# Two attentions taken by pairs of heads, one head on each half of TensorE's array

**Profile.** The page is one execution under the profiler, slowest core; times in us unless marked ns, Lnnn a source line. Parts: engine busy times, 40 slices in busy tenths (PEclk is TensorE's granted clock), DMA queues, the critical chain, the costliest instruction groups (busy, mean ns, idle before and its releaser), DMA issues.

```text
span 1501.3 us, 24484 instructions
## 1 busy us (share of the span) xinstructions
PE 1392.7 (93%) x10375; PEld 1056.3 (70%) x10375; DVE 711.7 (47%) x1161; ACT 507.9 (34%) x833; POOL 172.2 (11%) x76
## 2 busy tenths in 40 slices
PE   4998997999999999799998887899999999999995
PEld 3998997974789999698986876863444444444432
DVE  5764666445266576668985436441212212212113
ACT  2532333544343343356454122321222222222213
POOL 0000000000000000285880015500000000000000
PEclk8999999999999999999996997999999999999998
DMA  9755354239955545202506023307999999999993
GB/s 360 322 186 194 127 181 157 57 121 427 425 232 183 203 149 194 84 21 75 195 8 252 3 106 150 144 34 298 425 424 427 423 426 424 427 425 426 423 426 120
DMA packets 37506, 363.40 MB, mean 242 GB/s; under 512 B 5027, under 2 KB 6179, under 8 KB 8740
## 3 DMA queue, kind: packets, MB, share of 16 engines
q1 hardware_dynamic: 36692, 359.55, 59.7%
q0 software_dynamic: 720, 2.46, 0.8%
HBM read 359.30 MB, written 2.69 MB: 241 GB/s over the span
## 4 chain that ended last, share of the span: by engine, by line
PE 81%; DVE 12%; ACT 2%; POOL 2%; issue 2%; DMA 0%; DVEq 0%; SPq 0%; ACTq 0%
PE banks L1061 15%; PE banks L595 12%; PE banks L597 12%; PE banks L596 12%; PE banks L1086 8%; PE banks L1021 4%; PE banks L1012 4%; PE banks L728 2%; POOL slot_lo L532 2%; PE banks L573 2%; PE banks L677 2%; PE banks L864 1%; PE banks L651 1%; PE banks L634 1%; PE banks L584 1%
## 5 line engine op out<-in xcount | busy, mean ns | idle before, releaser
L595 PE MATMUL banks<-h_hi,gu_hi 128*128 128x256 f32 x704 | 200.8, 285 | 5.1 <-issue 5.1
L597 PE MATMUL banks<-h_hi,slot_lo 128*128 128x256 f32 x704 | 200.3, 285 | 0.8 <-issue 0.8
L596 PE MATMUL banks<-h_lo,gu_hi 128*128 128x256 f32 x704 | 200.3, 285 | 0.0
L595 PEld LDWEIGHTS banks<-h_hi,gu_hi 128*128 128x128 f32 x704 | 136.2, 193 | 5.5 <-issue 5.3
L597 PEld LDWEIGHTS banks<-h_hi,slot_lo 128*128 128x128 f32 x704 | 136.1, 193 | 1.0 <-issue 1.0
L596 PEld LDWEIGHTS banks<-h_lo,gu_hi 128*128 128x128 f32 x704 | 136.1, 193 | 0.1
L1941 DVE TENSOR_TENSOR out_lo<-banks,out_hi 128x512 fp32r<-128x512 f32 x64 | 44.3, 692 | 190.4 <-ACT out_hi L1424 190.4
L597 PE MATMUL banks<-slot_lo,slot_lo 128*128 128x256 f32 x416 | 119.1, 286 | 0.0
L1086 PE MATMUL banks<-ring,scr 128*64 128x512 f32 x512 | 116.9, 599 | 1.9 <-ACT scr L1418 1.9
L1061 PE MATMUL banks<-ring,scr 128*64 128x512 f32 x512 | 112.6, 593 | 0.0
L1061 PE MATMUL banks<-ring 128*64 128x512 f32 x512 | 112.6, 592 | 0.0
(11 more groups left out here) (406 smaller groups left out, 3135.5 us busy)
## 6 DMA issues: line engine op xcount, KB each, us to landing
ring<-ws SPq DMA_DIRECT2D x93, 1536.0 KB, 8.2
ring<-experts SPq DMA_DIRECT2D x64, 2048.0 KB, 10.0
ring<-experts SPq DMA_DIRECT2D x64, 1024.0 KB, 10.2
ring<-experts SPq DMA_DIRECT2D x1, 3072.0 KB, 10.8
scr<-bias_line POOLq DMA_DIRECT2D x4, 512.0 KB, 8.1
bias_line<-scr SPq DMA_DIRECT2D x1, 1536.0 KB
x<-xT SPq DMA_DIRECT2D x1, 1024.0 KB, 4.9
scr<-pool_w SPq DMA_DIRECT2D x1, 1024.0 KB, 8.0
```

The costliest lines, as they stand in the source:

```text
L595: nc.tensor.matmul(out, hi, move_hi, start=start, stop=False, skip_group_check=True)
L596: nc.tensor.matmul(out, hi, move_lo, start=False, stop=False, skip_group_check=True)
L597: return nc.tensor.matmul(out, lo, move_hi, start=False, stop=stop, skip_group_check=True)
```

**Starting point.**

| what | value |
|---|---|
| median of 3 runs | 1501.69 us (1495.86 to 1506.38) |
| profiled execution: time, span | 1502.99 us, 1501.3 us |
| granted clock, mean | 0.967 |
| busy: PE, VectorE, ScalarE | 93%, 47%, 34% of the span |
| DMA over the span | 363.40 MB, mean 242 GB/s |
| first attention, first score to output projection | 326.5 to 383.5 us |
| second attention, first score to the turns behind it | 796.4 to 826.9 us |

**Task.**

```python
# block 1: 16 heads, 256 tokens, causal, with a bias by distance
logits = jnp.einsum('bqhd,bqkhd->bqhk', q, k) * HEAD_DIM ** -0.5 + bias
p = jax.nn.softmax(where(causal, logits, -inf), axis=-1)
o = jnp.einsum('bqhk,bqkhd->bqhd', p, v)
x = x + o @ w_o[j]

# block 2: modulation of a vector c (its product is computed beside the attention of block 1)
mod = (jax.nn.silu(c) @ ada_w + ada_b)            # 1024 x 6144 weights

# block 2: 8 heads; every query keeps its 64 best keys by an index score
logits = einsum('bqhd,bqkhd->bqhk', qb, kg) * ATTN_HEAD_DIM ** -0.5 + bias
p = jax.nn.softmax(where(valid, logits, -inf), axis=-1)
attn = einsum('bqhk,bqkhd->bqhd', p, vg)
```

**Patch.** Both attentions go by pairs of heads. For each pair, the two heads' score matmuls alternate between the rows 0-63 and 64-127 of the array, and the two heads' value matmuls between its columns 0-63 and 64-127. VectorE's scaling, masks and maxima and ScalarE's copies of the turned weights take both heads in one instruction; the exponentials and the divisions stay one for each head and block. TensorE's order of a step is now: scores of the next pair, values of two pairs back, modulation, turns of the last pair. There are two buffers of pairs of weights in the first attention, three in the second, and one pair of turned weights. ScalarE's copy of the last output stands ahead of the copy of the turned weights.

```diff
@@ -216,8 +216,11 @@
         slot_lo = [rounded(f"slot_lo{q}", ring_at + 4 * SLOT * q, SLOT) for q in range(RING)]
 
         hq = sq
-        ex, pts = view(2048, 3, 384), view(3200, 2, 384)
-        nmax, rsum, rrec = small[:, 2:8], small[:, 8:14], small[:, 14:20]
+        def by_pair(a):
+            return a.rearrange("p (b h s) -> p b h s", h=2, s=384)
+
+        ex, pts = by_pair(view(2048, 4 * 384)), view(3584, 2, 384)
+        nmax, rsum, rrec1, rrec2 = (small[:, lo:lo + 8].rearrange("p (b h s) -> p b h s", b=2, h=2) for lo in (2, 10, 40, 20))
         q1, k1, v1, bias1 = view(4352, KC, T), view(6400, KC, T), view(8448, TB, D), view(10496, HEADS_1, T)
 
 
@@ -260,7 +263,7 @@
         bias2, mask2 = spare(4608, HEADS_2, T), spare(11776, 384)
         relu_i, iwT = view(2048, 8, T), view(4096, T)
         work, top8 = view(14128, 384), view(14512, 2, 8)
-        ex2, pts2 = spare(8704, 3, 384), spare(9856, 2, 384)
+        ex2, pts2 = by_pair(spare(8704, 6 * 384)), spare(12288, 2, 384)
 
         zs = spare(0, ZR, T)
         r_t, k_t, v_t, lo_t = zs[:, 0:4, :], zs[:, 4:8, :], zs[:, 8:12, :], zs[:, 12:14, :]
@@ -625,31 +628,49 @@
 
             def attention(heads, n0, qT, kT, v, ex, pts, o_banks, between=None):
 
-                for j in range(heads + 3):
-                    if j < heads:
-                        r, b = j % 2 * HEAD, B[j % 2]
-                        if n0 + j >= 2:
-                            pe.wait_ge(s_used, n0 + j - 1)
-                        lo = slice(r, r + HEAD)
-                        nc.tensor.matmul(b[:, 0:T], qT[lo, j // 2, P:T], kT[lo, j // 2, :], start=True, stop=True)
-                        nc.tensor.matmul(b[:, T:T + P], qT[lo, j // 2, 0:P], kT[lo, j // 2, 0:P], start=True, stop=True).then_inc(s_ready, 1)
-                    if 2 <= j <= heads + 1:
-                        a = j - 2
-                        pe.wait_ge(p_ready, n0 + a + 1)
-                        b, e = B[2 + a % 2], ex[:, a % 3, :]
+                def rows(p):
+                    return slice(p * HEAD, (p + 1) * HEAD)
+
+                def scores(j):
+                    if n0 + j:
+                        pe.wait_ge(s_used, n0 + j)
+                    for p in range(2):
+                        nc.tensor.matmul(B[p][:, 0:T], qT[rows(p), j, P:T], kT[rows(p), j, :], start=True, stop=True)
+                    for p in range(2):
+                        mm = nc.tensor.matmul(B[p][:, T:T + P], qT[rows(p), j, 0:P], kT[rows(p), j, 0:P], start=True, stop=True)
+                    mm.then_inc(s_ready, 1)
+
+                def turn(a):
+                    pe.wait_ge(p_ready, n0 + a + 1)
+                    for p in range(2):
                         for d, s in ((0, T), (P, 0), (2 * P, P)):
-                            mm = nc.tensor.transpose(b[:, d:d + P], e[:, s:s + P], ident)
-                        mm.then_inc(pt_ready, 1)
-                    if between is not None and j < heads:
+                            mm = nc.tensor.transpose(B[2 + p][:, d:d + P], ex[:, a % buffers, p, s:s + P], ident)
+                    mm.then_inc(pt_ready, 1)
+
+                def values(a):
+                    b = o_banks[a % len(o_banks)]
+                    pe.wait_ge(pts_ready, n0 + a + 1)
+                    if a >= len(o_banks):
+                        pe.wait_ge(o_copied, n0 + a - len(o_banks) + 1)
+                    head = [slice((2 * a + p) * HEAD, (2 * a + p + 1) * HEAD) for p in range(2)]
+                    for p in range(2):
+                        nc.tensor.matmul(b[rows(p), 0:T], v[:, 0, head[p]], pts[:, p, 0:T], start=True, stop=False, skip_group_check=True)
+                    for p in range(2):
+                        mm = nc.tensor.matmul(b[rows(p), P:T], v[:, 1, head[p]], pts[:, p, T:T + P], start=False, stop=True, skip_group_check=True)
+                    mm.then_inc(o_ready, 1)
+
+                pairs = heads // 2
+                buffers = ex.shape[1]
+                scores(0)
+                for j in range(pairs + 2):
+                    if j + 1 < pairs:
+                        scores(j + 1)
+                    if j >= 2:
+                        values(j - 2)
+                    if between is not None and j < pairs:
                         between(j)
-                    if j >= 3:
-                        a = j - 3
-                        pe.wait_ge(pts_ready, n0 + a + 1)
-                        r, b, pt = a % 2 * HEAD, o_banks[a // 2 % len(o_banks)], pts[:, a % 2, :]
-                        if a % 2 == 0 and (n0 + a) // 2 >= len(o_banks):
-                            pe.wait_ge(o_copied, (n0 + a) // 2 - len(o_banks) + 1)
-                        nc.tensor.matmul(b[r:r + HEAD, 0:T], v[:, 0, a * HEAD:(a + 1) * HEAD], pt[:, 0:T], start=True, stop=False, skip_group_check=True)
-                        nc.tensor.matmul(b[r:r + HEAD, P:T], v[:, 1, a * HEAD:(a + 1) * HEAD], pt[:, T:T + P], start=False, stop=True, skip_group_check=True).then_inc(o_ready, 1)
+                    if 1 <= j <= pairs:
+                        turn(j - 1)
 
 
             pe.wait_ge(ones_ready, 1)
@@ -678,10 +699,9 @@
                                           skip_group_check=True, tile_position=(0, r))
                 mm.then_inc(w_used, 1)
 
-            def two_modulations(head):
-                if head % 2:
-                    modulation(head - 1)
-                    modulation(head)
+            def two_modulations(j):
+                modulation(2 * j)
+                modulation(2 * j + 1)
 
 
             pe.wait_ge(const_loaded, 16)
@@ -817,7 +837,7 @@
 
             low_rank(6, slice(0, 128), 1, ATTN_W)
             pe.wait_ge(bonus_used, 1)
-            attention(HEADS_2, HEADS_1, q2, k2, v2, ex2, pts2, B[4:6])
+            attention(HEADS_2, HEADS_1 // 2, q2, k2, v2, ex2, pts2, B[4:6])
 
 
             pe.wait_ge(o_copied, (HEADS_1 + HEADS_2) // 2)
@@ -1166,23 +1186,25 @@
                 nc.scalar.activation(dst, PROJ_BANKS[u % 3][:, 0:n], func).then_inc(proj_used, 1)
 
             def attention(heads, n0, oT, ex, pts, o_banks):
-                for j in range(heads + 3):
-                    if j < heads:
+                for j in range(heads // 2 + 1):
+                    if j < heads // 2:
                         act.wait_ge(max_ready, n0 + j + 1)
-                        e, k = ex[:, j % 3, :], 2 * (j % 3)
-                        nc.scalar.activation(e[:, 0:T], e[:, 0:T], ACT.Exp, bias=nmax[:, k:k + 1], accum_out=rsum[:, k:k + 1])
-                        nc.scalar.activation(e[:, T:T + P], e[:, T:T + P], ACT.Exp, bias=nmax[:, k + 1:k + 2], accum_out=rsum[:, k + 1:k + 2]).then_inc(exp_ready, 1)
-                    if 2 <= j <= heads + 1:
-                        a = j - 2
+                        for p in range(2):
+                            for b, cols in ((0, slice(0, T)), (1, slice(T, T + P))):
+                                e = ex[:, j % ex.shape[1], p, cols]
+                                ins = nc.scalar.activation(e, e, ACT.Exp, bias=nmax[:, j % 2, b, p:p + 1], accum_out=rsum[:, j % 2, b, p:p + 1])
+                        ins.then_inc(exp_ready, 1)
+                    if j >= 1:
+                        a = j - 1
                         act.wait_ge(pt_ready, n0 + a + 1)
 
-                        if a >= 2:
-                            act.wait_ge(o_ready, n0 + a - 1)
-                        nc.scalar.activation(pts[:, a % 2, :], B[2 + a % 2][:, 0:384], ACT.Copy).then_inc(pts_ready, 1)
-                    if j >= 3 and j % 2 == 0:
-                        a = (j - 3) // 2
-                        act.wait_ge(o_ready, n0 + 2 * a + 2)
-                        nc.scalar.activation(oT[:, a, :], o_banks[a % len(o_banks)][:, 0:T], ACT.Copy).then_inc(o_copied, 1)
+                        if a:
+                            act.wait_ge(o_ready, n0 + a)
+                            nc.scalar.activation(oT[:, a - 1, :], o_banks[(a - 1) % len(o_banks)][:, 0:T], ACT.Copy).then_inc(o_copied, 1)
+                        nc.scalar.activation(pts, banks[:, 2:4, 0:384], ACT.Copy).then_inc(pts_ready, 1)
+                a = heads // 2 - 1
+                act.wait_ge(o_ready, n0 + a + 1)
+                nc.scalar.activation(oT[:, a, :], o_banks[a % len(o_banks)][:, 0:T], ACT.Copy).then_inc(o_copied, 1)
 
             act.wait_ge(ones_ready, 1)
             load_table(ACT.Sqrt)
@@ -1325,7 +1347,7 @@
             act.wait_ge(lora_out, 3)
             act.wait_ge(tilde_ready, 1)
             nc.scalar.activation(b6, banks[:, 6:8, :].rearrange("p a (b t) -> p (a b) t", b=2), ACT.Copy)
-            attention(HEADS_2, HEADS_1, o2, ex2, pts2, B[4:6])
+            attention(HEADS_2, HEADS_1 // 2, o2, ex2, pts2, B[4:6])
 
             def pair_bank(b0):
                 return banks[:, b0:b0 + 2, :].rearrange("p a (b t) -> p (a b) t", t=CH)
@@ -1516,29 +1538,32 @@
                     xb = x[:, 2 * b:2 * b + 2, :]
```

(42 more changed lines are left out.)

**Effect.** The edit hardly moved the run time (-0.46%).

The median after is 1490.57 us (1486.04 to 1494.61, 11 runs), before 1495.86 us in the same comparisons (1493.11 to 1506.38, 11 runs). The ratio, worked out over all these runs, is 0.9954 with a 95% interval of 0.9936 to 0.9972: the kernel is faster by about 6.9 us, 0.5%. The two medians alone lie 5.3 us apart. The profiled execution after took 1494.61 us, with a span of 1492.7 us.

A forecast was written before the change was run, and what follows sets the result against it. The prediction took weight transfers to bound the first attention and, after the change, VectorE the second. Its terms, +1.7 - 4.4 + 2 = -0.7 us, gave 1501 us, range 1494 to 1510.

The forecast's parts named there:

- the time that VectorE's pace would give it: Second attention: VectorE sets the pace, about 4.5 us a pair instead of 7.8, ending 4.4 us earlier.
- a loss of 2 us in the 192 turns behind it: Behind the second attention: with TensorE less busy, the 192 turns begin at half clock, giving about 2 us back.
- the weight transfers pace the first attention: First attention: two 1.5 MB transfers at 425 GB/s take 7.4 us; the last modulation cannot end before 379.04.
- the waits behind the last modulation cost 1.7 us: First attention's end: 4.46 us up to the output projection becomes about 6.1 us, so the stage loses 1.7 us.
- this loss reaches the end: First attention's 1.7 us loss enters the total in full: +1.7 - 4.4 + 2 = -0.7 us.
- The 2.6 us a head: Second attention: VectorE's cost of one head, from its being busy 3.35 us in 5.
- the 0.7 us saved: Second attention, per pair: five VectorE operations take two heads at once, each saving a fixed part of 0.14 us.
- The forecast's end of 822.5 us: Second attention: start at 797.7, tail of about 6 us after the third pair, end near 822.5 instead of 826.9.
- the pauses in the first attention might drop the clock there, for 20 us: First attention: gaps over 2 us halve the clock, a pair takes 9.9 us, total 1521; slower by over 1% 0.10.

**Why the prediction was wrong.**

The main cause of the outcome: in the second attention of the kernel before, TensorE was the bound only because it ran at the half clock, 1.2 GHz, for 23.9 us, at 3.89 us a head. By pairs, the matmuls of two heads overlap on the array's halves, and TensorE does two heads' scores in the 1.6 us that one took. VectorE then sets the pace at 4.10 us a pair, and the stretch falls from 30.49 to 22.67 us. Two runs show it from both sides. With the overlap alone forbidden, by a matmul of 4 columns between the heads, the stretch took 29.53 us. With head by head kept and the clock held at 2.4 GHz by seven idle-filling matmuls, it took 24.26 us, and the kernel was as fast as with pairs (ratio 0.9958, 0.9938 to 0.9978, against 0.9954, 0.9936 to 0.9972). In both VectorE is the engine busy nearly throughout (4.86 us in 5 by pairs, 4.7 head by head), so little should be left for the two cures together; no run had both.

The forecast was 1501 us, 0.7 us less than the 1501.69 us that three runs of the kernel before had given. In the eleven runs of the comparison that kernel took 1495.86 us, so 5.8 of the 10.4 us between the forecast and the measured 1490.57 us were in the starting point and not in the change. The rest is the change: -0.7 us forecast, -5.3 us by the two medians, -6.9 us by the ratio over all runs. Two steps failed, both in the second attention: the time that VectorE's pace would give it, put 3.4 us too long, and a loss of 2 us in the 192 turns behind it, which did not come. A gain of 1.7 us between the attentions was not foreseen.

Point by point:

- That the weight transfers pace the first attention, and that the waits behind the last modulation cost 1.7 us: borne out. The stage took 57.82 us before and 59.61 after, and in eight profiled kernels 57.8 to 58.0 head by head against 59.6 to 60.2 by pairs.
- That this loss reaches the end: missed. Behind the output projection a sum of squares took 3.70 us instead of 5.39, as a fall of the clock that had hit it no longer did; the stretch from the projection to the next network fell from 38.70 to 37.01 us. All three profiled kernels with the first attention head by head have 38.70, all five by pairs 37.01. So it goes with the change, but its cause was not isolated. Head by head the clock fell 3.0 to 3.7 us behind the start of the 24 small products that stand ahead of the sum (three kernels); by pairs it fell 8.4 to 8.7 us behind it (four) or not at all (one).
- That VectorE takes over the pace in the second attention: right in kind, wrong in size. A pair was put at 4.5 us; it measured 4.10. The 2.6 us a head behind that figure came from one window of 5 us which held a whole head's work and the start of the next; over each period of 3.88 us of one head VectorE is busy 2.40 to 2.42 us, and twice that less the 0.7 us saved is 4.1. The forecast's end of 822.5 us does not follow from its own terms either: from 797.7, three pairs of 4.5 us and a tail of 6 give 817.2, four give 821.7. The trace has VectorE's part run from 797.01 to 812.38, four pairs less the last pair's divisions (about 1.0 us, beside the tail), and 6.3 us of turns, copies and values behind, to 818.68. From its first score the attention was forecast to take 26.1 us and took 22.67. Of the 3.4 us between, the size of a pair is 1.6, the last divisions are 1.0, and 0.8 has no term in the sum; start and tail cancel.
- That a less busy TensorE would enter the 192 turns behind the attention at the half clock and lose 2 us there: this step failed outright. The clock rose earlier, at 810.3 instead of 824.2 us, though TensorE was busy 3.43 and 4.30 us in 5 where it had been busy throughout; the turns took 5.82 us, against 5.81 before.
- That the pauses in the first attention might drop the clock there, for 20 us: it did not happen. Every stretch of it after the change shows a granted clock of 1.00.

The three stages of the profiled executions give 1.8 - 1.7 - 7.8 = -7.7 us. The runs give -6.9 us (-4.2 to -9.6 by the interval, of 1496 us). With only the second attention by pairs the ratio was 0.9960 (0.9937 to 0.9982), with only the first 1.0014 (0.9987 to 1.0040), so the first attention's pairs contribute nothing that shows to the gain.

The Trainium skill, in "TensorE: Matmul & The Clock Gate", section "Part 3: Packing small matmuls — row/col tiling", says that matmuls on different parts of the array run concurrently. The trace agrees: two heads' scores in the 1.6 us of one. The same section puts this down to the engine's pulling weight loads ahead when they go to other rows of the array. That fits the run in which each head's matmuls were written together and the pair still took 1.6 us; no run here looked into the mechanism.

**What to carry to other kernels.**

When an engine is busy throughout, look first at the clock that it was granted. A TensorE at 0.50 is a bound that may be cured ahead of the stretch, in the idle gap where the clock fell, before anything within it is rewritten. Then count the chain to the end by hand, step by step: a part of the last unit's work on the pacing engine may lie beside the tail (here the last divisions, 1.0 us) and then it doesn't count. Take an engine's cost of one unit from a window of whole units, not of round microseconds. Where weight transfers pace a stretch, a faster engine turns into waits, and a coarser unit of work makes the tail behind the last transfer longer (here by 1.8 us).

**What the runs showed of the hardware.**

- In the second attention of the kernel before TensorE was busy for 20 us without a pause (801.7 to 822.1 us), its scores and values a head at a time on half of the array, and the clock stayed at 0.50 for 23.9 us. With pairs it was back after 10.2 us at a lower busy share, and with a small full-array matmul keeping the two heads of a pair apart after 13.7 us. What made it rise sooner was not isolated.
- In the kernel before, the fall in the second attention came in a pause of TensorE: the last scores were done at 799.0, the clock was down at 800.3 and the next matmul came at 801.7 us. Seven float32 matmuls of 256 columns in that pause, 3.3 us, in the run that had them, went with a clock of 1.00 through the whole attention.
- In four of the eight profiled executions, the kernel before and the kernel after among them, TensorE stood idle for 5.1 to 5.8 us near 140 us, with nothing in the profile that it waited for, and the clock was at 0.50 for 6.8 us from 141 to 143 us on. In these four the first attention began at 325.1 to 326.5 us, in the others, which have neither, at 317.4 to 318.8. So two spans can differ by 7 us by what happens far from the change; the stages, each measured from its own start, repeated within 0.7 us.
